# Reordering the mixer of the second block: convolution taps, weight splits, banks and matmul order

## What was changed

On GpSimd the taps are grouped by block of channels, four taps behind each of four sums, and its output-weight splits no longer wait for the normed queries and keys. On ScalarE the four output-weight splits move: two from inside the levels to behind the gates' activation, one behind the fox heads, one behind the LSTM's decays; two decays stand ahead of the head norms instead of one. On VectorE the recurrent output is copied a head earlier, and the LSTM's weights and the low parts of the output projection's input change places. On TensorE one pair of fox scores, not two, precedes the recurrent output, the transposes of the gate rows precede the last value product, two LSTM value products precede the transposes of `yy`, and two `keep` groups go. Some banks change.

```diff
--- before.py
+++ after.py
@@ -209,7 +209,7 @@
                     turn(lab)
                 for g in range(2):
                     turn((pre, m, g))
-            turn(("bvo", 1), 3)
+            turn(("bvo", 1), 6)
             for g in range(cross):
                 turn((pre, P, g), 7 - 2 * g)
 
@@ -278,9 +278,9 @@
         for lab, b in ((("P2", 0), 1), (("P2", 1), 2), (("P1", 0), 3), (("P1", 1), 4),
                        (("P2", 2), 5), (("P2", 3), 0), (("P1", 2), 1), (("P1", 3), 2)):
             turn(lab, b)
-        for (t, half), b in zip(order(True), (3, 5, 2, 3)):
+        for (t, half), b in zip(order(True), (0, 1, 2, 3)):
             turn(("yy", t, half), b)
-        for (t, c), b in zip(((0, 0), (0, 1), (1, 0), (1, 1)), (4, 0, 5, 1)):
+        for (t, c), b in zip(((0, 0), (0, 1), (1, 0), (1, 1)), (4, 5, 0, 1)):
             turn(("w2", c, t), b)
         for (t, half), b in zip(order(False), (6, 7, 2, 3)):
             turn(("n5", t, half), b)
@@ -809,21 +809,18 @@
             G(V.memset(xT[:, 0:5, :], 0.0), "row_zero")
             pool.wait_ge(sg("hl_A"), 1)
 
-            tap_from = (0, 0, 3, 6, 9, 12, 14, 16)
-
             def conv(i):
 
-                for tap in range(tap_from[i], tap_from[i + 1]):
-                    b, k = tap // 4, tap % 4
-                    if k == 0:
-                        gone(pool, ("bqk", b // 2))
-                        G(V.tensor_scalar(bc[:, b, :], bz[:, b, :], col("b_conv", 12 + b), None, ALU.mult))
-                        continue
+                b = i - 1
+                if b not in range(4):
+                    return
+                gone(pool, ("bqk", b // 2))
+                G(V.tensor_scalar(bc[:, b, :], bz[:, b, :], col("b_conv", 12 + b), None, ALU.mult))
+                for k in range(1, 4):
                     G(V.tensor_scalar(m["mt"][:, k:S], bz[:, b, 0:S - k], col("b_conv", 4 * (3 - k) + b), None, ALU.mult))
                     G(V.tensor_tensor(bc[:, b, k:S], bc[:, b, k:S], m["mt"][:, k:S], ALU.add), "b_pre")
 
             grow("hl", m, conv)
-            pool.wait_ge(sg("qk_n"), 2)
             lo.upto(pos[("w2", 1), 1])
             n_sq[0] += 2 * TT
             norm()
@@ -1145,7 +1142,6 @@
                     A(V.activation(rs[:, 0:4 * S], aq.rearrange("p b s -> p (b s)"), ACT.Square))
                     A(V.activation(rs[:, 4 * S:8 * S], ak.rearrange("p b s -> p (b s)"), ACT.Square), "qk_sq")
                 if i == 7:
-                    hi.upto(pos[("av",), 1] + NW)
                     for k in range(4):
                         A(V.activation(rs[:, k * 512:(k + 1) * 512], see(act, ("qkss", k))[:, :], ACT.Ln, scale=1.0 / HD,
                                        bias=c_eps), frees=("qkss", k))
@@ -1160,7 +1156,7 @@
                 gone(act, ("cig", t))
             A(V.activation(cg[:, :, :], cg[:, :, :], ACT.Silu), "cg_act")
             V.preload_act_table_set("natural_log_exp_and_others")
-            hi.upto(pos[("w2", 1), 1])
+            hi.upto(pos[("av",), 1] + NW)
 
             def probs(hd):
                 act.wait_ge(sg("s_max"), hd + 1)
@@ -1181,6 +1177,7 @@
                         gone(act, ("co", t))
                     A(V.activation(osq[:, TT * AD:TT * (AD + BD)].rearrange("p (t n) -> p t n", t=TT), o_all[:, :, AD + BD:D],
                                    ACT.Square), "oc_sq")
+            hi.upto(pos[("w2", 0), 1])
             mt = see(act, "mT")[:, :].rearrange("p (a t r) -> p a t r", a=2, t=TT)
             A(V.activation(em.rearrange("p (t h) -> p t h", t=TT), mt[:, 0, :, 0:BH], ACT.Exp, scale=-1.0))
             A(V.activation(iT.rearrange("p (t h) -> p t h", t=TT), mt[:, 1, :, 0:BH], ACT.Copy), frees="mT")
@@ -1200,10 +1197,12 @@
 
             act.wait_ge(sg("o_fox"), 1)
             A(V.activation(osq[:, 0:TT * AD].rearrange("p (t n) -> p t n", t=TT), o_all[:, :, 0:AD], ACT.Square), "o_sq")
-            decay(0)
+            for hd in range(2):
+                decay(hd)
             head_rstd(0, 24, 1)
-            for hd in range(1, BH):
+            for hd in range(2, BH):
                 decay(hd)
+            hi.upto(pos[("w2", 1), 1])
             split_x(quarters("yy", True)[0:2])
             for t in range(TT):
                 gone(act, ("bvo", t))
@@ -1835,7 +1834,7 @@
                 C(V.tensor_tensor(row, see(dve, ("s", hd))[:, 0:384], r3, ALU.add), frees=("s", hd))
                 C(V.tensor_reduce(nmx[:, hd * TT:hd * TT + 1], row[:, 0:P], AX.X, ALU.max, negate=True))
                 C(V.tensor_reduce(nmx[:, hd * TT + 1:hd * TT + 2], row[:, P:3 * P], AX.X, ALU.max, negate=True), "s_max")
-                if hd == 2:
+                if hd == 1:
                     for t in range(TT):
                         C(V.tensor_copy(o_all[:, t, AD + BD:AD + 2 * BD], see(dve, ("co", t))[:, 0:BD]), frees=("co", t))
                 if hd == 5:
@@ -1880,19 +1879,18 @@
             dve.wait_ge(sg("o_sq"), 1)
             mean_squares(0, osq[:, 0:TT * AD], AH)
             tick("hs_ready")
+            weighted(0)
             exponents(2)
-            weighted(0)
+            weighted(1)
             dve.wait_ge(sg("hs_rstd"), 1)
             scaled(o_all[:, :, 0:AD], 0, AH)
             tick("o_a")
             exponents(3)
-            weighted(1)
             evac("yy", [(xT, "out_g_2", 0)], None, order(True)[0:1])
             weighted(2)
             evac("yy", [(xT, "out_g_2", 0)], None, order(True)[1:2])
-            split_x("yy", quarters("yy", True), [0])
             weighted(3)
-            split_x("yy", quarters("yy", True), [1])
+            split_x("yy", quarters("yy", True), [0, 1])
             gone(dve, "mT")
             for t in range(TT):
                 ps = see(dve, ("bo", t))[:, 0:BH * 65].rearrange("p (h n) -> p h n", h=BH)
@@ -2515,27 +2513,24 @@
 
             pe.wait_ge(sg("qk_n"), 2)
             pe.wait_ge(sg("c_rows"), 1)
-            for b in range(2):
-                fox_scores(b)
+            fox_scores(0)
             recurrent_out()
             ao = [take(("ao", t)) for t in range(TT)]
             for b in range(AH // 2):
-                if b and b + 1 < AH // 2:
+                if b + 1 < AH // 2:
                     fox_scores(b + 1)
                 for hd in (2 * b, 2 * b + 1):
-                    if hd == AH - 2:
-                        keep(("pT", hd), 5)
                     fox_transposes(hd)
                     if b:
                         fox_values(hd - 2)
-            for hd in (AH - 2, AH - 1):
-                fox_values(hd)
+            fox_values(AH - 2)
             pe.wait_ge(sg("m_rows"), 1)
             ps = take("mT")
             for a, row in enumerate((mS, iF)):
                 for t in range(TT):
                     ins = T.transpose(ps[:, (TT * a + t) * P:(TT * a + t + 1) * P], row[:, t * P:(t + 1) * P], ident[:, :])
             done(ins, "mT")
+            fox_values(AH - 1)
             pe.wait_ge(sg("b_act"), 1)
             for t in range(TT):
                 gone(pe, ("bvo", t))
@@ -2571,10 +2566,10 @@
             for b in range(BH // 2):
                 lstm_scores(b)
             bo = [take(("bo", t)) for t in range(TT)]
-            lstm_values(0)
-            keep(("yy", 0, 0), 4)
+            for hd in range(2):
+                lstm_values(hd)
             transposes("yy", lambda t, half: pe.wait_ge(sg("o_a"), 1), order(True)[0:2])
-            for hd in range(1, BH):
+            for hd in range(2, BH):
                 lstm_values(hd)
             out_proj("w2", {2: lambda: transposes("yy", lambda t, half: pe.wait_ge(sg("o_done"), 1), order(True)[2:4])})
             norm("n5", {(1, 0): 15})
```

## The computation

```python
def _mixer(h, lb, w_in, b_in, a_q_g, a_k_g, b_conv_w, out_g, w_out):
    ...
    z = h @ w_in + b_in
    (a_q, a_k, a_v, a_f, b_qk, b_v, b_i, b_f, b_o, c_q, c_f, c_i, c_g) = _split_cols(z)
    qa = _rms(_heads(a_q, A_HEADS), a_q_g)
    ka = _rms(_heads(a_k, A_HEADS), a_k_g)
    ca = jnp.cumsum(jax.nn.log_sigmoid(a_f.astype(f32)), axis=1).transpose(0, 2, 1)
    oa = _fox_attention(qa, ka, _heads(a_v, A_HEADS), ca)
    qk = jax.nn.silu(_causal_dwconv(b_qk, b_conv_w))
    qb, kb = jnp.split(qk, 2, axis=-1)
    ob = _mlstm_chunkwise(_heads(qb, B_HEADS), _heads(kb, B_HEADS), _heads(b_v, B_HEADS), ...)
    ...
    oc = _hgrn2_chunkwise(jax.nn.silu(_heads(c_q, C_HEADS)), logf, _heads(c_i, C_HEADS))
    ya = _rms(_merge(oa), g_a...)
    yb = jax.nn.sigmoid(b_o) * _rms(_merge(ob), g_b...)
    yc = jax.nn.silu(c_g) * _rms(_merge(oc), g_c...)
    y = jnp.concatenate([ya, yb, yc], axis=-1)
    return y @ w_out
```

## Baseline

| what | value |
|---|---|
| time, median of 3 runs | 1818.49 us (1815.46 to 1818.59) |
| time of the profiled execution | 1818.59 us, span 1816.9 us |
| TensorE matmul busy | 1783.6 us (98%) |
| VectorE, ScalarE, GpSimd busy | 1404.5, 1131.6, 115.1 us (77, 62, 6%) |
| chain that ended last | TensorE 89%, VectorE 7%, ScalarE 1%, issue 1% |

### Profiler output for the unedited kernel

One profiled execution on the slowest core, in us unless ns is written; L12 is line 12 of the kernel. 1 busy time (PEld: TensorE's weight loads), 2 busy tenths in 40 slices (PEclk: granted clock), 3 DMA queues, 4 the chain that ended last, 5 costly groups with the idle time before them and its releaser, 6 DMA issues.

```text
span 1816.9 us, 25802 instructions
## 1 busy us (share of the span) xinstructions
PE 1783.6 (98%) x10010; PEld 1542.8 (85%) x10010; DVE 1404.5 (77%) x1164; ACT 1131.6 (62%) x942; POOL 115.1 (6%) x133
## 2 busy tenths in 40 slices
PE   7999999999999999999999999999999999999999
PEld 6779999998888888888888888888888788789998
DVE  6565455656888988989889889888888879767775
ACT  6344344463677777776777767777767745745553
POOL 7000000000000000000000000000000008500000
PEclk9999999999999999999999999999999999999999
DMA  7445565542899998998998989989989944325561
GB/s 237 163 141 182 189 199 171 171 155 71 323 381 347 353 373 317 387 370 323 378 371 328 371 318 388 364 321 383 372 324 373 319 134 136 120 82 185 175 206 49
DMA packets 244356, 479.27 MB, mean 264 GB/s; under 512 B 11759, under 2 KB 80137, under 8 KB 244249
## 3 DMA queue, kind: packets, MB, share of 16 engines
q1 hardware_dynamic: 243385, 476.43, 73.3%
q10 hardware_dynamic: 864, 1.31, 0.2%
HBM read 476.66 MB, written 1.05 MB: 263 GB/s over the span
## 4 chain that ended last, share of the span: by engine, by line
PE 89%; DVE 7%; ACT 1%; issue 1%; DMA 0%; POOL 0%; DVEq 0%; ACTq 0%; SPq 0%; POOLq 0%
PE bank L1980 27%; PE bank L1982 27%; PE bank L1981 27%; DVE wl L438 2%; PE bank L2299 1%; PE bank L2331 1%; DVE xT L1296 1%; DVE xTl L1239 1%; PE bank L2368 0%; PE bank L1949 0%; PE bank L2369 0%; DVE h L1309 0%; DVE xn L1252 0%; PE bank L2103 0%; ACT xn L854 0%
## 5 line engine op out<-in xcount | busy, mean ns | idle before, releaser
L1980 PE MATMUL bank<-wh,xTh 128*128 128x512 f32 x1568 | 620.7, 396 | 4.3 <-DVE wl L438 2.8
L1982 PE MATMUL bank<-wh,xTl 128*128 128x512 f32 x1568 | 612.0, 390 | 0.0
L1981 PE MATMUL bank<-wl,xTh 128*128 128x512 f32 x1568 | 611.2, 390 | 0.0
L1543 DVE TENSOR_TENSOR wl<-raw,wh 128x2048 fp32r<-128x2048 f32 x224 | 512.2, 2291 | 92.6 <-ACT wh L1027 90.9
L1027 ACT ACTIVATE wh<-raw 128x2048 fp32r<-128x2048 f32 x224 | 429.2, 1918 | 120.7 <-PE bank L1982 120.7
L1980 PEld LDWEIGHTS bank<-wh,xTh 128*128 128x128 f32 x1568 | 295.2, 188 | 66.5 <-DVE wl L438 3.7
L1982 PEld LDWEIGHTS bank<-wh,xTl 128*128 128x128 f32 x1568 | 294.8, 188 | 62.7
L1981 PEld LDWEIGHTS bank<-wl,xTh 128*128 128x128 f32 x1568 | 295.3, 188 | 58.5
L438 DVE TENSOR_TENSOR wl<-raw,wh 128x2048 fp32r<-128x2048 f32 x112 | 254.7, 2292 | 68.3 <-ACT wh L431 66.5
L1980 PE MATMUL bank<-xTh,wh 128*128 128x256 f32 x1024 | 290.8, 284 | 1.2 <-DVE xTl L1239 0.8
L1981 PE MATMUL bank<-xTl,wh 128*128 128x256 f32 x1024 | 289.8, 283 | 0.0
(11 more groups left out here) (379 smaller groups left out, 1384.6 us busy)
## 6 DMA issues: line engine op xcount, KB each, us to landing
raw<-in_moe_w_up SPq DMA_DIRECT2D x112, 1024.0 KB, 7.7
arena<-in_moe_w_gate SPq DMA_DIRECT2D x96, 1024.0 KB, 7.4
raw<-in_moe_w_down SPq DMA_DIRECT2D x96, 1024.0 KB, 7.2
raw<-in_w_up SPq DMA_DIRECT2D x22, 1024.0 KB, 5.5
raw<-in_moe_w_gate SPq DMA_DIRECT2D x16, 1024.0 KB, 7.5
arena<-in_moe_w_down SPq DMA_DIRECT2D x16, 1024.0 KB, 7.4
raw<-in_gla_w_in SPq DMA_DIRECT2D x12, 1024.0 KB, 7.8
raw<-in_w_in SPq DMA_DIRECT2D x12, 1024.0 KB, 6.3
```

Source lines behind the costliest of these rows:

```text
L1543: V.tensor_tensor(wl[:, s, :], moe_raw(c)[0], wh[:, s, :].bitcast(F32), ALU.subtract).then_inc(lo_moe, 1)
L1980: T.matmul(o, xh, yh, start=first, stop=False)
L1981: T.matmul(o, xh, yl, start=False, stop=False)
L1982: return T.matmul(o, xl, yh, start=False, stop=last)
```

## A guess before measuring

The prediction took TensorE as longest engine, but the last HGRN levels as a ring across GpSimd, ScalarE, VectorE and TensorE. It summed 4 + 0.4 + 0.6 to about 5 us, giving 1823.5 us, range 1817.5 to 1830.

## Measured

The edit cost 0.99% of the run time.

The changed kernel takes 1834.95 us (median of 4 runs, 1834.20 to 1839.47) against 1818.54 us before (median of 4, 1815.46 to 1818.72): 1.0099 times as long, 95% interval 1.0080 to 1.0119, or some 16 to 18 us more. The profiled execution took 1839.33 us, span 1837.6 us.

What follows compares the result with a forecast made beforehand.

Steps and rivals of the forecast that it cites:

- All taps come ahead of the sixth sums: GpSimd, HGRN levels: all sixteen taps precede sums that ended at 1543.67 us, so these end near 1552, 8.4 us later.
- Only about 4 us pass on: Norm logarithms start 4.6 us later; about 4 pass on, since scaled queries and keys ended exactly when TensorE's projections did.
- the very ring: Last HGRN levels: GpSimd's sums, ScalarE's exponentials, VectorE's products and TensorE's scores run as a ring; TensorE alone sets no pace.
- The dropped warm-up matmuls: TensorE: these matmuls filled idle time, so dropping them gives nothing.
- The decays and the split ahead of the operand rounding: The second decay ahead of the head norms and the split ahead of the operand rounding cost about 0.6 us.
- The earlier copy of the recurrent output and the later second pair of scores cancel: Copying one head earlier frees banks, but the second scores now follow the recurrent matmuls, which cancels it.
- the transposes ahead of the last value product: TensorE: placing these transposes ahead of the last value product costs about 0.4 us.
- A longer low clock in the output projection: Granted clock there averaged 0.78 over 12 us; more idle ahead could lengthen that by 1 us, or shift it.
- The way to end not slower: Taps at 0.9 us instead of 2.89, sums by 1547, no low clock in the output projection: 1815.5 us.

## Review

### Why the prediction was right in direction and wrong in size

The main cause: in the changed kernel the second half of the value projection writes a PSUM bank that the scores of the HGRN part's level 64 fill just before it, and the grouping of GpSimd's convolution taps delays the reading of those scores. With both put back (bank 3 for bank 6, and three taps between the sums for four), the stretch from the first tap to the first softmax of the fox part (the softmax attention) fell from 64.08 to 53.16 us (53.21 before the change) and the time from 1.0099 to 1.0037 of before. The rest of the loss is 3.1 us in the stretch from there to the fox outputs and 4.1 us from there to the output projection. The prediction said 1823.5 us, at most 1830; the kernel took 1834.95.

- *All taps come ahead of the sixth sums, so the logarithms of the query and key norms start 4.6 us later, and about 4 us pass on.* Right in kind, somewhat small. They started 8.66 us later in the profile, of which 2.9 were lost ahead of the change, so 5.75. With the bank alone put back, so that only this delay was left in it, the stretch was 5.5 us longer than before (58.71 against 53.21).
- *Only about 4 us pass on, because TensorE runs out of projections at 1559.11.* This is the step that failed most: it took the end of the projections as unchanged. That holds only if the projection runs during the wait for the sums, and its bank moved from 3 to 6. VectorE reads the level's scores out of bank 6 behind its next two products, and these wait for exponentials that ScalarE ran at 1561.98, behind 5.0 us of the norms' logarithms and exponentials, which the late sums had held up to 1556.93. So the projection was put behind the very ring that had become late. It waited 5.42 us. Putting the bank back in the changed kernel shortened the stretch by 5.4 us; with the taps undone and the bank kept the bank still cost 3.5 us. Taps and bank cost 5.5 and 3.5 us each by itself and 10.9 together, 1.9 more than their sum; behind the 5.42 us wait the projection ran at a granted clock of 0.50 at first, with starts 0.43 us apart instead of 0.23. The prediction gave this bank no price.
- *The dropped warm-up matmuls (on the identity, issued by `keep`) filled idle time, so they give nothing.* Very likely wrong. They shorten no wait, but without them the granted clock was 0.54 and 0.50 in the 8 us behind a wait of 1.52 us, and with them 1.00. Putting them back in the kernel with taps and banks undone shortened the stretch from the first fox softmax to the fox outputs from 21.41 to 19.24 us. The time went from 1.0037 to 1.0023 of before, with intervals that overlap, so that gain is not shown. At the low clock this stretch took 21.3 to 21.5 us and at 1.00 at most 19.4, so the clock sets it; but with the value bank alone put back the clock stayed at 1.00 without warm-up matmuls, so that they are what holds it is not shown. The clock's levels here are 0.50 and 1.00, 1.2 and 2.4 GHz. The Trainium skill, "TensorE: Matmul & The Clock Gate", section "What's actually happening", says that the lower level is the default and that activity releases the clock; these traces agree: behind the 5.42 us wait the clock was 0.50, and matmuls started 0.23 us apart again from 1570.5 us on, while the projection ran.
- *The decays and the split ahead of the operand rounding cost about 0.6 us.* Much too small: the stretch from the fox outputs to the output projection grew by 4.1 us. The prediction counted work of ScalarE and not what its split of 1.9 us starts, GpSimd's subtraction of 4.5 us, which now ran beside VectorE's low parts of the projection's input. One of these took 2.84 us in the changed kernel (4.51 us in the kernel with taps and banks undone) instead of 0.69. In the kernel with taps and banks undone, the splits put back at their old places took the stretch from 16.99 to 13.02 us and the time from 1.0037 to 1.0019 of before. The Trainium skill, "GPSIMD Engine Reference", section "8. Key points", says that GpSimd shares its interfaces to SBUF with VectorE and contends with VectorE's instructions that have two SBUF inputs; VectorE's subtraction here is of that kind, and the trace agrees: its 0.69 us became 2.84 us. The banks of the transposes of the output projection's input also stand in this stretch: they made TensorE wait 1.25 and 1.54 us in the changed kernel, and the slow subtraction 1.33 us. Putting these banks back with the splits still late gave nothing (16.99 us against 17.02), as the wait for the subtraction grew instead. The splits were not put back with these banks kept, so the share of each in the 4.1 us stays open.
- *The earlier copy of the recurrent output and the later second pair of scores cancel, and the transposes ahead of the last value product cost 0.4 us.* Somewhat small. At a clock of 1.00 and with the warm-up matmuls back, the stretch to the fox outputs was 19.24 us against 18.18, so this order costs about 1.1 us. Which of the three parts holds it was not tried.
- *A longer low clock in the output projection, up to 1 us.* Not seen: from its first matmul to the first addition to `h` it took 20.30 us both before and after, and its first 12 us had a granted clock of 0.79 both times.
- *The way to end not slower: all taps at 0.9 us, the late sums by 1547, no low clock in the output projection.* It did not come. Five of the taps' instructions and one sum still took 2.4 to 3.2 us, the sums ended at 1555.95 (1553.0 without the 2.9 us lost ahead), and the low clock stayed.

What else stays open is small: with both the warm-up matmuls and the splits back, the gains would leave 0.0005 of the time if they add, which is less than these intervals resolve, and that was not run.

### What to carry to other kernels

A bank number is a dependency: for each one that moves, look up who fills the bank before, who reads that out, and behind what that reader stands in its own list; here one digit put 5.7 us of projection behind a ring that the same change made late. When work moves on one engine, follow it to the engine that it releases and to what runs beside that at the new time. Matmuls that only fill idle time may be worth their clock: check the granted clock behind the wait that they fill, not the wait.

### What the runs showed of the hardware

- VectorE's subtraction with both inputs in SBUF did not merely slow down beside GpSimd's: it ended about 0.55 us after it each time (GpSimd's ended at 1612.73 us and VectorE's at 1613.28 in the changed kernel, 1598.34 and 1598.90 with taps and banks undone), so it seems to have waited for nearly all of it. The other way round, a tap of GpSimd that takes 0.93 us took 2.84 us beside a weight subtraction of VectorE in the changed kernel.
- The granted clock fell from 1.00 to 0.50 behind a wait of 1.80 us with the taps alone undone, and to 0.54 and then 0.50 behind one of 1.52 us with taps and banks undone. It did not fall with the value bank alone undone, where waits of 2.25, 2.26 and 1.51 us left it at 1.00 up to 1592 us. So the length of one wait does not tell whether the clock falls.
